# A two-layer decoder trunk on one core: heads 6 and 7 of the second layer's routing projected for both token chunks from one load of their weights

### What is the reference?

```python
def peer(xn, w_q, sub_keys, u_tab, v_tab):
    q = (xt @ w_q).reshape(t, PEER_HEADS, 2, PEER_HALF)
    s = jnp.einsum("thpd,hpnd->thpn", q, sub_keys).astype(jnp.float32)
    s1, i1 = lax.top_k(s[:, :, 0], PEER_TOPK)
    s2, i2 = lax.top_k(s[:, :, 1], PEER_TOPK)
    ...
    top_s, pos = lax.top_k(cand, PEER_TOPK)
    idx = jnp.take_along_axis(cand_idx, pos, axis=-1)
    g = jax.nn.softmax(top_s, axis=-1).astype(xn.dtype)
    def chunk(args):
        xc, ic, gc = args
        u = jnp.take(u_tab, ic, axis=0)
        a = jnp.einsum("cd,chkd->chk", xc, u)
        w = gc * jax.nn.gelu(a, approximate=False)
        vv = jnp.take(v_tab, ic, axis=0)
        return jnp.einsum("chk,chkd->cd", w, vv)
```

### What does the change do?

In layer 1, heads 6 and 7 have one weight piece for both chunks. Chunk 0 (phase 2) is routed for heads 6 and 7 in groups 8 and 10 of its own phase instead of group 15 of phase 1 and group 0 of phase 2. Chunk 1 (phase 3) takes its heads in the order 6, 7, 0, 1, 2, 3, 4, 5: five are routed in groups 11 to 15 of phase 2, and three in groups 0, 2 and 4 of phase 3. Before, they were routed in groups 9 to 15 of phase 2 and group 0 of phase 3. The indexes and gates of phase 3 are stored by a head's place in that order. The first 6 groups of phase 3 are unrolled instead of 2.

```diff
+SHARED = [6, 7]
+ORDER_LAST = SHARED + [h for h in range(HEADS) if h not in SHARED]
+LAST_SIDES = 6
+
+def place_of(ph, h):
+    return ORDER_LAST.index(h) if ph == PHASES - 1 else h
...
-    for h in range(7):
+    for h in range(6):
         side[1, 9 + h] += [("route", 2, h)]
-        side[2, 9 + h] += [("route", 3, h)]
-    side[2, 0] += [("route", 2, 7)]
-    side[3, 0] += [("route", 3, 7), ("final", 0)]
+    side[2, 8] += [("route", 2, 6)]
+    side[2, 10] += [("route", 2, 7)]
+    for g, h in zip((11, 12, 13, 14, 15), ORDER_LAST):
+        side[2, g] += [("route", 3, h)]
+    side[3, 0] += [("route", 3, ORDER_LAST[5]), ("final", 0)]
+    side[3, 2] += [("route", 3, ORDER_LAST[6])]
+    side[3, 4] += [("route", 3, ORDER_LAST[7])]
...
     if kind == "q":
-        return (kind, 0, tile[2]) if tile[1] < 2 else tile
+        return (kind, 0, tile[2]) if tile[1] < 2 else (kind, 2, tile[2]) if tile[2] in SHARED else tile
...
-            for g in range(2):
-                group(base + g, g, PHASES - 1, 0)
+            for g in range(LAST_SIDES):
+                group(base + g, g % 2, PHASES - 1, g // 2)
                 sides(SIDE[PHASES - 1, g])
-            with act.Fori(1, GROUPS // 2) as i:
+            with act.Fori(LAST_SIDES // 2, GROUPS // 2) as i:
...
-                col = (ph % 2) * P + TOPK * h
+                at_ = TOPK * place_of(ph, h)
+                col = (ph % 2) * P + at_
...
-                dve.tensor_scalar(gates[:, ph % 2, TOPK * h:TOPK * h + TOPK], gexp[:, :], gstat[:, 2:3], None,
+                dve.tensor_scalar(gates[:, ph % 2, at_:at_ + TOPK], gexp[:, :], gstat[:, 2:3], None,
```

More of the change, by code:

```diff
@@ L972, in _ @@
                     pe.wait_ge(acc_read, PHASES - 1)
-                group(base + g, g, first=(g == 0))
-            with pe.Fori(1, GROUPS // 2 - 1) as i:
+                group(base + g, g % 2, first=(g == 0))
+            with pe.Fori(LAST_SIDES // 2, GROUPS // 2 - 1) as i:
                 for par in range(2):
@@ L1365, in _ @@
             place_row(last)
-            for g in range(2):
-                group(base + g, g, last, routes_of(SIDE[group_before(last, g)]), g == 0)
+            for g in range(LAST_SIDES):
+                group(base + g, g % 2, last, routes_of(SIDE[group_before(last, g)]), g == 0)
                 if g == 0:
@@ L1371, in _ @@
                     side(step)
-            with dve.Fori(1, GROUPS // 2) as i:
+            with dve.Fori(LAST_SIDES // 2, GROUPS // 2) as i:
                 for par in range(2):
```

### Where does the old version spend its time?

One profiled execution on the slowest core, in us unless ns is written; L12 is line 12 of the kernel. 1 busy time (PEld: TensorE's weight loads), 2 busy tenths in 40 slices (PEclk: granted clock), 3 DMA queues, 4 the chain that ended last, 5 costly groups with the idle time before them and its releaser, 6 DMA issues.

```text
span 1628.2 us, 17186 instructions
## 1 busy us (share of the span) xinstructions
PE 1330.9 (82%) x4558; PEld 768.0 (47%) x4558; DVE 1073.0 (66%) x2529; ACT 468.4 (29%) x1427; POOL 1013.0 (62%) x1099
## 2 busy tenths in 40 slices
PE   7999789888885899887877789989868877777775
PEld 7887544444552564354444366545434432222222
DVE  4248689988775445638778835674878985555555
ACT  0203343333332222433233222451333321111112
POOL 0006677777547656667666654675776777777764
PEclk9999898999998999899888899999999988888887
DMA  9519999999999999999999999999999999999997
GB/s 336 185 53 372 397 399 409 405 404 405 379 391 378 396 393 394 409 405 390 401 401 403 401 376 384 397 397 393 400 403 409 409 411 409 410 409 410 410 409 272
DMA packets 224232, 619.20 MB, mean 380 GB/s; under 512 B 18914, under 2 KB 90652, under 8 KB 224156
## 3 DMA queue, kind: packets, MB, share of 16 engines
q0 software_dynamic: 147456, 536.94, 83.7%
q1 hardware_dynamic: 76699, 81.36, 15.0%
HBM read 617.17 MB, written 1.05 MB: 380 GB/s over the span
## 4 chain that ended last, share of the span: by engine, by line
PE 36%; DMA 22%; POOL 13%; issue 12%; DVE 9%; ACT 5%; POOLq 0%; SPq 0%; DVEq 0%; ACTq 0%
DMA u_ring<-in_peer_u_dram,idx_now 20%; PE acc L795 18%; PE tile L765 13%; POOL u_ring L520 7%; POOL v_ring L520 7%; DVE u_ring L1010 4%; ACT diag L610 2%; DMA v_ring<-in_peer_v_dram,idx_now 2%; ACT gelus L604 2%; PE xf L765 1%; PE tile L897 1%; PE tile L924 1%; PE tile L892 1%; PE tile L928 0%; PE tile L787 0%
## 5 line engine op out<-in xcount | busy, mean ns | idle before, releaser
L795 PE MATMUL acc<-v_ring,diag 128*128 128x512 f32 x1780 | 852.9, 637 | 118.5 <-ACT diag L610 74.0
L1010 DVE CUSTOM_DVE_ANT_0 u_ring<-u_ring,xf 128x1024 f32<-128x1024 f32 x512 | 613.2, 1216 | 270.2 <-DMA u_ring<-in_peer_u_dram,idx_now 267.2
L520 POOL DMA_INDIRECT v_ring<-in_peer_v_dram,idx_now x512 | 495.4, 968 | 294.5 <-issue 121.9
L795 PEld LDWEIGHTS acc<-v_ring,diag 128*128 128x128 f32 x1780 | 359.9, 207 | 581.3 <-issue 565.9
L520 POOL DMA_INDIRECT u_ring<-in_peer_u_dram,idx_now x512 | 503.3, 983 | 173.4 <-issue 126.5
L596 ACT ACTIVATE gelus<-dots 128x8 f32<-128x8 f32 x64 | 13.4, 209 | 515.4 <-DVE dots L1010 515.4
L610 ACT ACTIVATE diag<-ident,gelus 128x128 f32<-128x128 f32 x448 | 137.8, 388 | 2.1
L765 PE MATMUL tile<-w_ring,fT 128*128 128x256 f32 x480 | 110.4, 384 | 6.4 <-DVE fT L1159 6.4
L765 PEld LDWEIGHTS tile<-w_ring,fT 128*128 128x128 f32 x480 | 92.0, 192 | 30.3 <-issue 12.0
L604 ACT ACTIVATE gelus<-gelus,gates 128x1 f32<-128x1 f32 x512 | 102.1, 281 | 4.9 <-ACT gelus L596 3.3
L714 ACT ACTIVATE gexp<-best,gstat 128x16 f32<-128x16 f32 x32 | 9.8, 307 | 306.9 <-DVE best L1300 306.9
(11 more groups left out here) (170 smaller groups left out, 1043.0 us busy)
## 6 DMA issues: line engine op xcount, KB each, us to landing
w_ring<-in_peer_wq_dram SPq DMA_DIRECT2D x23, 1024.0 KB, 16.5
w_ring<-in_w_out_dram SPq DMA_DIRECT2D x12, 1024.0 KB, 16.8
w_ring<-in_w_kv_dram SPq DMA_DIRECT2D x12, 1024.0 KB, 16.9
u_ring<-in_peer_u_dram,idx_now POOLq DMA_INDIRECT x512, 11.5
v_ring<-in_peer_v_dram,idx_now POOLq DMA_INDIRECT x512, 11.0
w_ring<-in_w_in_b_dram SPq DMA_DIRECT2D x8, 1024.0 KB, 16.5
u_ring<-in_w_in_a_dram SPq DMA_DIRECT2D x4, 1024.0 KB, 12.2
w_ring<-in_w_mem_kv_dram SPq DMA_DIRECT2D x4, 1024.0 KB, 15.4
```

The lines of the kernel that those rows point to most:

```text
L520: pool.indirect_dma_start(ring[:, s, :], None, rows_[:, :], bass.IndirectOffsetOnAxis(idx_now[:, column + s:column + s + 1], 0), element_o ...
L795: ins = pe.matmul(acc[:, 512 * n:512 * n + 512], diag[:, par * G + s, :], v_ring[:, s, 512 * n:512 * n + 512], start=(first and s == 0), s ...
L1010: dve.tensor_tensor_reduce(u_ring[:, s, :], u_ring[:, s, :], xf[:, :], 1.0, 0.0, ALU.mult, ALU.add, dots[:, par * G + s:par * G + s + 1])\
```

### How fast was the old version?

| what | value |
|---|---|
| time of three runs | 1630.38 us median, 1630.02 to 1630.99 |
| span of the profiled execution | 1628.2 us |
| PE busy | 1330.9 us, 82% |
| DVE busy | 1073.0 us, 66% |
| ACT busy | 468.4 us, 29% |
| POOL busy | 1013.0 us, 62% |
| weight pieces of the routing (`peer_wq`) through the ring | 23 loads of 1024 KB |
| instructions | 17186 |

### What was predicted before the run?

The prediction took the kernel as bound by transfers from its first gathers to its end. Two weight pieces fewer, priced at 5.6 us between 5.1 and 6.3, gave 1630.4 - 5.6 = 1624.8 us, range 1621.8 to 1628.8.

### Faster or slower?

New time over old: 0.9965, so close to no change.

| | before | after |
|---|---|---|
| time, median of six runs | 1630.35 us (1628.82 to 1631.07) | 1625.31 us (1623.38 to 1625.77) |
| span of the profiled execution | 1628.2 us | 1623.3 us |

The ratio of the runs is 0.9965, with a 95% interval of 0.9954 to 0.9975: 5.0 us less by the medians, 0.31%, and 4.1 to 7.5 us less by the interval. The forecast was 1624.8 us, with a range of 1621.8 to 1628.8.

What follows compares the result with a forecast made beforehand.

Steps and rivals of the forecast that it cites:

- That DMA bounds the kernel: From first gathers to the end transfers set the pace; last phase at 408 GB/s, DMA share 1.03, PE, DVE, POOL partly idle.
- The price of a piece: Two pieces of 1.0486 MB go: 5.1 us by the gathers' rate, 6.3 us at 3.0 us per MB; 5.6 us taken.
- The sum: Whole kernel: 1630.4 - 5.6 = 1624.8 us; chance of faster by over 0.2% 0.80.
- The way to the other side: Head 6's projection joins attention and output projection; PE frees v slots late, 8 us lost, end about 1633 us; little weight.
- The loss of 1 or 2 us: Milder form of PE freeing v slots late around head 6's projection, called likelier than losing 8 us.
- That the saving of a load arrives whole, because all share one queue: Every MB stands in the one queue that sets the end, so the transfers' saving should arrive whole at the end.
- the stretch at 1120 to 1140 us (377 GB/s): Last attention step, output projection and feed-forward norm: PE busy 20.00 of 20 us, 377 GB/s; share 1.06, requests still queued.
- That the other additions are free: No added arithmetic, only another order; phase 3 has room on PE, DVE, ACT; four more unrolled groups cost few instruction loads.

### Why was the prediction right, and how far?

The main cause is shown: the change takes two loads of 1.0486 MB out of a DMA queue that sets the pace from the first gathers to the end. With two such loads taken out of the kernel before, in its old order, it took 1625.22 us where the kernel before took 1631.11 us, 5.9 us less; with the new order and all loads kept it took 1630.73 us, no different. The two heads that lose their own weights in the first of these runs pick other rows, but as many of them. The change itself brought 5.0 us (1630.35 to 1625.31 us).

**That DMA bounds the kernel** was read from 83.7% plus 15.0% of the 16 engines' span, and from a last phase at 408 GB/s while PE, DVE and POOL have idle time. It held: phase 2, where the loads went, became 5.4 us shorter in the trace, and the rest of the run kept its length to 0.5 us.

**The price of a piece** (one load of a head's query weights, 1.0486 MB) was set between 2.57 us (the rate of the gathers) and 3.16 us (the share of engine time that the hardware queue took), 5.6 us for two. Six loads taken away, three in each of two phases, saved 18.7 us, 3.1 us each (2.7 to 3.6 us by the interval of the ratio, 0.9869 to 0.9902), so the upper price fits and that of the gathers lies just outside. The small rest has a reason too: 3.16 us is time of all 16 engines at a share of 1.00, and at the 1.03 of a full queue it is 3.07 us. Why a MB of weights costs more is argued and not shown: where the weights run almost alone (1.38 of 1.40 MB at 1131 to 1135 us) the rate is 350 GB/s, beside 408 for the gathers, and their packets are about 1 KB (3.66 MB in 3624 packets at 1120 to 1140 us), those of the gathers 3.6 KB. No run changed the packets alone, and the two streams differ in their queue as well. The Trainium skill, page "Perfetto Trace Analysis", section "DMA Optimizations", says that small DMAs, under 2 KB, carry a significant overhead for each transfer; the two rates are in line with it for packets of that size.

**The sum**, 1630.4 less 5.6 us for the two pieces, came out within 0.5 us, and that closeness is in part luck. The 5.6 us lay between the two prices; at the 3.1 us that six loads bear out the two pieces should give 6.2 us, and the change gave 5.0 by the medians. The interval of the ratio (0.9954 to 0.9975, or 4.1 to 7.5 us) holds both numbers, so the difference of 1.2 us is not established. The stretch at 1100 to 1120 us, with a DMA share of 0.98 instead of 1.03, would be 1.0 us by itself, but it does not show as a net loss: over the whole of phase 2 the share reads 1.03 with and without the change, and the kernel before with two loads fewer has no dip there but one to 0.99 at 980 to 1000 us.

**The way to the other side** was that PE, with head 6's projection joined to attention and output projection, frees v slots late and the queue runs dry, for 8 us. The first half came: POOL's longest wait for a v slot in PE's output projection grew from 9.5 to 12.5 us, and with head 6 routed one group later it was 6.8 us. The second half did not: the queue stayed full there (1.06), as 3.69 MB of weights ran in it. The loss of 1 or 2 us that the prediction called likelier was not measured: with the new order and all loads kept the time stays within 0.8 us of that before. A small dip did come 20 us earlier, but head 6 is not its cause: it begins 10 us before PE's output projection, and with head 6's route one group later the kernel took 1625.69 us and had the same share of 0.98. What makes this dip stays open. POOL waited 2.0 us for PE just ahead of it, but also 1.8 us at this place in the run with three loads fewer in each phase, which had none. The mean clock granted to PE at 1080 to 1100 us was 0.83 of its full 2.4 GHz in both runs with the dip, but it was 0.83 in that run as well, so the clock alone does not explain it either.

**That the saving of a load arrives whole, because all share one queue,** held for the two pieces of this change, and is wrong as a rule. The prediction read the stretch at 1120 to 1140 us (377 GB/s) as one where PE threatens the queue. It saw that the share of 1.06 meant a full queue, but not what kept it full: four weight loads ran while POOL waited 9.5 us for PE. With six loads of one phase taken away, three of these four went too, the share there fell to 0.76, and the kernel gained 11.5 us instead of the 18.7 us that six loads spread over two phases were worth. If the other three were worth 3.1 us each, these three brought 2.2 us together, by this estimate. The two loads of the change cost it nothing there, as the ring still had others to issue at that moment: 3.69 MB of weights ran in that stretch after the change, 3.66 MB before.

**That the other additions are free** held. The three routes in phase 3 left it at 347.6 us, and unrolling four more groups added one instruction load (36 for 35); with both in place and all loads kept the time was that before.

### What carries over to other kernels?

In a kernel bound by transfers, price a load that is to go by its own queue's share of engine time for each MB, not by the mean rate of the largest stream: here six loads of 1.05 MB were worth 3.1 us each, where the rate of the gathers gave 2.6. Before counting on it, look at when it runs: a load that is in flight while the main stream's issuer waits for another engine fills a gap and is worth little if it goes. Read the rate and the DMA share together: here 377 GB/s with a share of 1.06 was a full queue with many weight packets, and 270 GB/s with 0.76 was a queue that had run dry.

### What did the runs show of the hardware?

The DMA share of a full queue reads 1.03 under gathers and 1.06 in a stretch with many weight packets. The 8 slots of v did not carry the queue over one output projection of PE: POOL waited for a slot for 9.5 us in the kernel before and 12.5 us in the changed one, and with only one weight load left to fill the 10.4 us of such a wait the engines stood idle for about 3.5 us and ran well below their rate for as long again.
